# A hybrid backbone step on one core: three tiles of tokens meet all experts in streamed blocks instead of gathering theirs

## The chip, the core and the metric
One NeuronCore of a Trainium2 chip runs the whole step as one program. The metric is the device time of one execution in microseconds. Everything is f32. The engines are PE (TensorE), VectorE (DVE in the rows), ScalarE (ACT), GpSimd (POOL) and SyncE (SP, which issues most loads). SBUF has 128 partitions, and so a tile is 128 tokens.

## The reference, cut to what matters
Two layers (DEPTH = 2) with weights of their own work on two groups: the prompt, 128 tokens (tile 0), and the sample, 512 tokens (tiles 1 to 4). Each layer mixes tokens (attention beside a long convolution) and then runs PEER: each token picks 16 of 16384 experts in each of 8 heads, 128 choices in all.
```python
def _peer(h, wq, sub_keys, u_tab, v_tab):
    q = (xt @ wq).reshape(T, P_HEADS, 2, KEY_HALF)
    s = jnp.einsum('thpk,hpnk->thpn', q, sub_keys).astype(jnp.float32)
    s1, i1 = lax.top_k(s[:, :, 0], P_TOPK)
    s2, i2 = lax.top_k(s[:, :, 1], P_TOPK)
    cand = (s1[..., :, None] + s2[..., None, :]).reshape(T, P_HEADS, P_TOPK * P_TOPK)
    cidx = (i1[..., :, None] * N_KEYS + i2[..., None, :]).reshape(T, P_HEADS, P_TOPK * P_TOPK)
    top, pos = lax.top_k(cand, P_TOPK)
    idx = jnp.take_along_axis(cidx, pos, axis=-1)
    g = jax.nn.softmax(top, axis=-1).astype(h.dtype)
    def block(args):
        x_i, i_i, g_i = args
        u = jnp.take(u_tab, i_i, axis=0)
        a = jax.nn.gelu(jnp.einsum('td,thkd->thk', x_i, u))
        return jnp.einsum('thk,thkd->td', a * g_i, jnp.take(v_tab, i_i, axis=0))
```
An expert is a row u and a row v of 1024 words each. Its output for a token is gelu(x·u) times the gate g times v.

## The kernel before, in words
The order of the work is written out by hand. `phases()` makes three lists of letters, one for the prompt's dense part of layer 0 and one per layer; `follow` (L555) walks the same list on every engine and advances one generator per letter, so that each engine meets the pieces in the same order. PE alone takes some dense pieces earlier (`dense_first`). Between two lists all engines meet (`meet`). The letters are: P, a piece of the prompt's dense part (of layer 1, while the sample is still in layer 0); C and F, modulation and convolution filters; D, a piece of the sample's dense part, whose last pieces are the query products (L1089), scores (L1099) and the sorting into the best 16 of each half (`best_sixteen`, L1831); R0 to R4, pieces of the routing of tile 0 to 4 (`route`, L1930; for tile 1 `route_heads`, L1911, two heads a piece); E, one operation in tile 0's experts; G and V, first gathers and one token pair of the sample's experts.

**Tile 0's experts** go in quads of four: GpSimd gathers the u rows and, apart, the v rows (`gather_half`, L2215, 0.5 MB each), VectorE makes the dots (L1972), ScalarE the tanh (L1425), and VectorE adds weight times v into `eacc` (L1997). They lie beside the sample's dense part.

**The sample's experts** (`expert_step("s", ...)`) gather for each of 4 x 128 choices per layer one row of u and v together for 128 tokens (`gather`, L2229, 1 MB) into eight buffers, four in `gbufs` and four in `arena`. VectorE makes the dot (L1972), ScalarE gelu and a diagonal matrix of the weights (L1435, L1438, L1442, L1459), and PE multiplies the diagonal with the v row in two halves of 512 columns and sums in PSUM (L1152). Some values are added by VectorE instead (L1997). `add_experts` (L2041 to L2047) adds the sum of a tile to x, and in layer 1 `squares` (L1449) and `finish_tile` (L2051) make the final norm. Beside it lie the queries of tiles 2 to 4 (tile 1's come first), the routing of tiles 2 to 4 and of tile 0, and in layer 0 the prompt's dense part of layer 1.

The routing of a tile makes 50 candidates per head (L1872), takes the best 16 (L1881, L1884, L1889), finds their places (L1895, L1897), and turns places into expert numbers by comparing with `iota` and summing (L1951, L1954, L1956; L1922 to L1924 for tile 1); L1909 scales the softmax. SP loads the weights through a ring of 6144 words, in the order of use.

## Time and profile before
| | us |
|---|---|
| median of three runs | 4765.94 |
| the three runs | 4771.3, 4765.48, 4765.94 |
| span of the profiled execution, first to last instruction | 4768.1 |
| PE busy | 3755.3 (79%) |
| VectorE busy | 3240.7 (68%) |
| ScalarE busy | 1557.8 (33%) |
| GpSimd busy | 2123.6 (45%) |
| moved by DMA | 1604.72 MB, 337 GB/s over the span |

The profile is of one execution, whose own time is not told apart from the three; its span lies inside their spread. Busy shares are means over stages that have different limits, so the rows by stage matter more. A busy PE is one with a matmul in flight; its records overlap, so the time of one is longer than the distance to the next.

### The profile page before, as it was taken

What the parts mean: (1) busy time and instruction counts of PE and PEld (TensorE: products, weight loads), DVE (VectorE), ACT (ScalarE), POOL (GpSimd) and SP (SyncE); (2) the same over time, 40 slices, a digit from 0 to 9 for tenths busy, and PEclk for the clock granted to TensorE, in tenths of its full rate; (3) what the DMA queues carried; (4) which work ended last, traced back from release to release, by engine and by line L of the source; (5) the groups of instructions that cost most, each with busy time, mean ns of one, the idle gap of its engine ahead of it and who ended that gap; (6) DMA issues with size and microseconds to landing.
All of it is one profiled execution on the core that took longest, in us unless ns stands there. A gap on an engine that the chain in (4) does not pass through costs nothing.

```text
span 4768.1 us, 42016 instructions
## 1 busy us (share of the span) xinstructions
PE 3755.3 (79%) x12514; PEld 2012.6 (42%) x12514; DVE 3240.7 (68%) x7387; ACT 1557.8 (33%) x4510; POOL 2123.6 (45%) x1771
## 2 busy tenths in 40 slices
PE   7988789796797766767877689989599677777776
PEld 4547465445453232423533256446454233222222
DVE  1323688768798976666567768867789866755554
ACT  2311341001234434434333333100234444444443
POOL 2330265464344434455344356546244444444443
PEclk8989899898899888888988899999799999999999
DMA  7655487676799989999999778867599999999998
GB/s 273 208 209 216 161 278 283 255 284 240 318 416 406 386 338 404 413 410 388 395 419 419 292 257 278 335 211 291 232 381 411 402 406 419 413 416 421 422 421 337
DMA packets 268415, 1604.72 MB, mean 337 GB/s; under 512 B 31686, under 2 KB 34034, under 8 KB 112540
## 3 DMA queue, kind: packets, MB, share of 16 engines
q0 software_dynamic: 234880, 1395.89, 74.0%
q1 hardware_dynamic: 33308, 206.16, 11.2%
q8 instruction: 100, 1.64, 0.1%
q14 instruction: 127, 1.04, 0.1%
HBM read 1590.62 MB, written 11.30 MB: 336 GB/s over the span
## 4 chain that ended last, share of the span: by engine, by line
PE 32%; DMA 30%; DVE 24%; issue 6%; ACT 5%; POOL 4%; SPq 0%; DVEq 0%; ACTq 0%; POOLq 0%
DMA sb_arena<-in_peer_uv,sb_idx 15%; PE ps L1152 11%; DMA sb_gbufs<-in_peer_uv,sb_idx 11%; PE ps L1048 7%; DVE sb_gbufs L1972 5%; DVE sb_arena L1972 3%; DVE sb_eacc L1997 3%; PE ps L1089 2%; PE ps L756 2%; POOL sb_gbufs L2215 2%; PE ps L729 1%; DMA sb_ring<-in_w_oab 1%; ACT sb_small L1438 1%; DVE sb_arena L1954 1%; DVE sb_arena L1956 1%
## 5 line engine op out<-in xcount | busy, mean ns | idle before, releaser
L1152 PE MATMUL ps<-sb_gbufs,sb_dge 128*128 128x512 f32 x1792 | 901.7, 652 | 290.8 <-ACT sb_dge L1459 286.5
L1152 PE MATMUL ps<-sb_arena,sb_dge 128*128 128x512 f32 x1792 | 874.6, 637 | 258.7 <-ACT sb_dge L1459 258.7
L2229 POOL DMA_INDIRECT sb_gbufs<-in_peer_uv,sb_idx x512 | 626.3, 1223 | 907.1 <-PE ps L1152 734.1
L2229 POOL DMA_INDIRECT sb_arena<-in_peer_uv,sb_idx x512 | 618.9, 1209 | 740.6 <-PE ps L1152 616.7
L1972 DVE CUSTOM_DVE_ANT_0 sb_gbufs<-sb_gbufs,sb_keep 128x1024 f32<-128x1024 f32 x512 | 625.2, 1233 | 375.7 <-DMA sb_gbufs<-in_peer_uv,sb_idx 374.3
L1972 DVE CUSTOM_DVE_ANT_0 sb_arena<-sb_arena,sb_keep 128x1024 f32<-128x1024 f32 x512 | 621.9, 1229 | 330.5 <-DMA sb_arena<-in_peer_uv,sb_idx 328.8
L1152 PEld LDWEIGHTS ps<-sb_gbufs,sb_dge 128*128 128x128 f32 x1792 | 356.2, 208 | 797.8 <-ACT sb_dge L1459 406.7
L1152 PEld LDWEIGHTS ps<-sb_arena,sb_dge 128*128 128x128 f32 x1792 | 348.5, 202 | 752.4 <-ACT sb_dge L1459 377.0
L1435 ACT ACTIVATE sb_small<-sb_small 128x2 f32<-128x2 f32 x512 | 104.1, 203 | 1515.1 <-DVE sb_small L1972 1512.8
L2215 POOL DMA_INDIRECT sb_gbufs<-in_peer_uv,sb_idx x256 | 340.6, 1330 | 322.4 <-DVE sb_small L1972 144.7
L2215 POOL DMA_INDIRECT sb_gbufs<-in_peer_uv,sb_idx_v x256 | 334.8, 1308 | 236.5 <-DVE sb_eacc L1997 168.7
L1997 DVE SCALAR_TENSOR_TENSOR sb_eacc<-sb_gbufs,sb_small,sb_eacc 128x1024 f32<-128x1024 f32 x315 | 411.2, 1306 | 27.0 <-DMA sb_gbufs<-in_peer_uv,sb_idx_v 11.6
L1442 ACT ACTIVATE sb_small<-sb_small 128x1 f32<-128x1 f32 x1024 | 340.5, 379 | 49.1 <-ACT sb_small L1438 1.5
L1438 ACT ACTIVATE sb_small<-sb_small 128x1 f32<-128x1 f32 x1024 | 340.3, 379 | 17.2
L1459 ACT ACTIVATE sb_dge<-sb_ident,sb_small 128x128 f32<-128x128 f32 x896 | 317.9, 395 | 16.6
L1972 DVE CUSTOM_DVE_ANT_0 sb_gbufs<-sb_gbufs,sb_h2p 128x1024 f32<-128x1024 f32 x256 | 312.9, 1257 | 7.5 <-DMA sb_gbufs<-in_peer_uv,sb_idx 7.2
L1089 PE MATMUL ps<-sb_hT,sb_ring 128*128 128x128 f32 (+1 forms) x1536 | 309.5, 359 | 6.6 <-DMA sb_ring<-in_w_wq 4.9
L1048 PE MATMUL ps<-sb_hT,sb_ring 128*128 128x128 f32 (+1 forms) x1152 | 264.1, 388 | 26.2 <-DMA sb_ring<-in_w_gb 14.6
L1089 PEld LDWEIGHTS ps<-sb_hT,sb_ring 128*128 128x128 f32 x1536 | 232.8, 205 | 90.6 <-issue 29.1
L1048 PEld LDWEIGHTS ps<-sb_hT,sb_ring 128*128 128x128 f32 x1152 | 165.4, 197 | 127.6 <-issue 120.9
L899 PE MATMUL ps<-sb_hT,sb_ring 128*128 128x128 f32 (+1 forms) x768 | 218.8, 444 | 0.0
L899 PEld LDWEIGHTS ps<-sb_hT,sb_ring 128*128 128x128 f32 x768 | 123.6, 199 | 104.9 <-issue 104.1
(278 smaller groups left out, 4317.2 us busy)
## 6 DMA issues: line engine op xcount, KB each, us to landing
sb_ring<-in_w_wq SPq DMA_DIRECT2D x48, 1024.0 KB, 7.6
sb_keep<-in_w_ada POOLq DMA_DIRECT2D x52, 512.0 KB, 6.1
sb_ring<-in_w_hy SPq DMA_DIRECT2D x24, 1024.0 KB, 8.1
sb_ring<-in_w_oab SPq DMA_DIRECT2D x18, 1024.0 KB, 7.8
sb_ring<-in_w_ga SPq DMA_DIRECT2D x16, 1024.0 KB, 8.1
sb_ring<-in_w_gb SPq DMA_DIRECT2D x16, 1024.0 KB, 8.1
sb_ring<-in_w_out SPq DMA_DIRECT2D x14, 1024.0 KB, 7.9
sb_gbufs<-in_peer_uv,sb_idx POOLq DMA_INDIRECT x768, 10.7
```

Source lines behind the costliest of these rows:

```text
L899: m = pe.matmul(ps[:, b, 0:T], w[:, k, c * 128:c * 128 + 128], v.hT[:, k, 0:T], start=(k == 0), stop=(k == 7))
L1048: m = pe.matmul(ps[:, b, 0:T], lhs, rhs, start=(k == ks[0]), stop=(k == ks[-1]))
L1089: m = pe.matmul(ps[:, b, 0:w1 - w0], w[:, k, (i % 2) * 128:(i % 2) * 128 + 128], v.hT[:, k, w0:w1], start=(k == 0), stop=(k == 7))
L1152: q = pe.matmul(ps[:, c, :], dge[:, b, :], gbuf[b][:, D + c * 512:D + c * 512 + 512], start=(h == 0 and i == 0), stop=(h == HALVES - 1 and ...
L1435: act.activation(dcube[:, q:q + 2], dots[:, q:q + 2], ACT.Square, scale=GELU_A ** 0.5 / GELU_C).then_inc(Z["sq"], 1)
L1438: act.activation(dth[:, i:i + 1], dots[:, i:i + 1], ACT.Tanh, scale=dcube[:, i:i + 1], bias=dots[:, i:i + 1]).then_inc(Z["th_e"], 1)
L1442: act.activation(dw[:, i:i + 1], dth[:, i:i + 1], ACT.Identity, scale=dgate[:, i:i + 1], bias=dgate[:, i:i + 1]).then_inc(Z["w_ready"], 1)
L1459: act.activation(dge[:, q + i, :], ident[:, :], ACT.Copy, scale=dw[:, q + i:q + i + 1]).then_inc(Z["diag"], 1)
L1972: dve.tensor_tensor_reduce(gbuf[b][:, 0:D], gbuf[b][:, 0:D], h2, GELU_C if group == "s" else 1.0, 0.0, ALU.mult, ALU.add, dots[:, q:q + 1] ...
L1997: m = dve.scalar_tensor_tensor(out=eacc, in0=gbuf[b][:, D:2 * D], scalar=dw[:, q:q + 1], in1=eacc, op0=ALU.mult, op1=ALU.add)
L2215: nc.gpsimd.indirect_dma_start(out=gbuf[b][:, c0:c0 + D], out_offset=None, in_=halves, in_offset=bass.IndirectOffsetOnAxis(ap=(idx_v if va ...
L2229: nc.gpsimd.indirect_dma_start(out=gbuf[b], out_offset=None, in_=I["peer_uv"], in_offset=bass.IndirectOffsetOnAxis(ap=idx[:, n + SLOTS:n + ...
```

## The change
Tiles 2, 3 and 4 (`WHOLE`) gather nothing. After all queries a window of work without blocks begins. There the routing of tiles 1 to 4 is made (R1 to R4). For tiles 2 to 4 the numbers of the chosen experts are split into row and column of a 128 x 128 table (VectorE), row, column and gate are transposed on PE (T), and 32 turns per tile (G) build for four tokens at a time the full gate matrix: a one-hot of the rows times a gate-weighted one-hot of the columns. GpSimd makes the row one-hots, for tile 4 half of them; VectorE the others. ScalarE copies the result into a staging buffer and writes it, in 24 pieces of 1 MB per layer, to a tensor `gates` in DRAM. Then 128 blocks (B) follow. Block b holds the 128 experts that end in column b: SP loads their u rows, transposed ahead in the new input `peer_ut`, and their v rows (rows of `peer_uv` that lie 128 rows apart), and every eighth block a chunk of gates. PE multiplies u with 384 tokens, ScalarE and VectorE make gelu, GpSimd multiplies with the gates, and PE multiplies with v, two blocks later, and sums for three tiles in six banks of PSUM. Tile 1 is gathered as tile 0 is, in quads (Q): 8 of 33 steps of quads lie in the window, the others among the blocks. The queries of all four tiles are made together. In layer 0 the prompt's dense part of layer 1 (P) lies in the window, and the prompt's routing (R0) among the blocks. In both layers the functions of the old sample experts go away.
```diff
-        self.parts = [(0, 1), (1, 4)] if self.latent else [(0, 1)]
+WHOLE = (2, 3, 4)
+NW = len(WHOLE) * 128
+BLOCKS = NK
+FOUR = 4
+TURNS = 128 // FOUR
+UVBUFS = 3
+GCHUNK = 8
+ABUFS = 4
+LAG = 2
+QUADS_AHEAD = 8
+def onehots_by_pool(t):
+    return FOUR if t < WHOLE[-1] else FOUR // 2
+def window(layer):
+    route = [[(f"R{t}", 5.5)] * PIECES for t in range(1, TILES)]
+    base = route[0] + route[1]
+    for t in WHOLE:
+        base += [(f"T{t}", 2.0)]
+        gates = [(f"G{t}", 1.4)] * TURNS
+        if t < WHOLE[-1]:
+            for k in range(TURNS):
+                base.append(gates[k])
+                if k % (TURNS // PIECES) == 1:
+                    base.append(route[t][k // (TURNS // PIECES)])
+        else:
+            base += gates
+    others = [("Q", QUADS_AHEAD * UNITS, 0.3, 1.0)]
+    if layer + 1 < DEPTH:
+        others.append(("P", len(GR[0].pace()), 0.0, 0.95))
+    return merged(base, others)
+def dense_experts(layer):
+    base = [("B", 1.0)] * (BLOCKS + LAG)
+    others = [("Q", UNITS * (QUADS + 1 - QUADS_AHEAD), 0.01, 0.94)]
+    if layer + 1 < DEPTH:
+        others.append(("R0", PIECES, 0.3, 0.8))
+    else:
+        others += [("Y0", 1, 0.2, 0.3), ("Y1", 1, 0.96, 0.98)]
+    return merged(base, others)
...
+        out.append(("z", layer, order + window(layer) + dense_experts(layer)))
...
+# SP
+                for i in range(BLOCKS):
+                    if i + 2 < BLOCKS:
+                        u_load(layer, i + 2)
+                    v_load(layer, i)
+                    if i % GCHUNK == 4 and i + 4 < BLOCKS:
+                        g_load(layer, i // GCHUNK + 1)
...
+# PE
+                    for u in range(FOUR):
+                        m = pe.matmul(ps[:, n % 2, u * 128:u * 128 + 128], rows_of[n % 2][:, u, :], columns_of[n % 2][:, u, :], start=True, stop=True)
...
+                for i in range(BLOCKS + LAG):
+                    if i < BLOCKS:
+                        n = BLOCKS * layer + i
+                        claim(i % 2, Z["b_dve"], 2 * n + 2)
+                        pe.wait_ge(*u_arrived(layer, i))
+                        for k in range(KD):
+                            m = pe.matmul(ps[:, i % 2, 0:NW], u_block[i % UVBUFS][:, k, :], h2T[:, k, :], start=(k == 0), stop=(k == 7))
+                        m.then_inc(Z["b_u"], 1)
+                    if i >= LAG:
+                        j = i - LAG
+                        pe.wait_ge(Z["b_a"], BLOCKS * layer + j + 1)
+                        pe.wait_ge(*v_arrived(layer, j))
+                        for w in range(len(WHOLE)):
+                            for c in (0, 1):
+                                m = pe.matmul(ps[:, 2 + 2 * w + c, :], a_block[j % ABUFS][:, w * 128:w * 128 + 128], v_block[j % UVBUFS][:, c * 512:c * 512 + 512],
+                                              start=(j == 0), stop=(j == BLOCKS - 1), skip_group_check=True)
...
+# ScalarE
+                        act.activation(buf, ps[:, i % 2, 0:NW], ACT.Square, scale=GELU_A ** 0.5).then_inc(Z["b_act"], 1)
+                        act.wait_ge(Z["b_dve"], 2 * n + 1)
+                        act.activation(buf, buf, ACT.Tanh, scale=GELU_C).then_inc(Z["b_act"], 1)
...
+# VectorE
+                    for u in range(FOUR):
+                        k = FOUR * i + u
+                        m = dve.tensor_scalar(columns_of[n % 2][:, u, :], iota[:, :], column[:, k:k + 1], weight[:, k:k + 1], ALU.is_equal, ALU.mult)
...
+                    if 1 <= i <= BLOCKS:
+                        n, buf = BLOCKS * layer + i - 1, act_of[(i - 1) % 3]
+                        dve.wait_ge(Z["b_act"], 2 * n + 2)
+                        dve.scalar_tensor_tensor(out=buf, in0=buf, scalar=1.0, in1=ps[:, (i - 1) % 2, 0:NW], op0=ALU.add, op1=ALU.mult).then_inc(Z["b_dve"], 1)
+                    if i < BLOCKS:
+                        n, buf = BLOCKS * layer + i, act_of[i % 3]
+                        dve.wait_ge(Z["b_act"], 2 * n + 1)
+                        dve.scalar_tensor_tensor(out=buf, in0=buf, scalar=1.0, in1=ps[:, i % 2, 0:NW], op0=ALU.add, op1=ALU.mult).then_inc(Z["b_dve"], 1)
...
+# GpSimd
+                    for u in range(onehots_by_pool(t)):
+                        k = FOUR * i + u
+                        m = pool.tensor_scalar(rows_of[n % 2][:, u, :], iota[:, :], row[:, k:k + 1], None, ALU.is_equal)
...
+                        pool.wait_ge(Z["b_dve"], 2 * n + 2)
+                        split = [p.rearrange("p (s t) -> p s t", t=STAGED) for p in (a_block[j % ABUFS], act_of[j % 3])]
+                        pool.tensor_tensor(split[0], split[1], g_chunk[c % 2][:, :, j % GCHUNK * STAGED:(j % GCHUNK + 1) * STAGED], ALU.mult).then_inc(Z["b_a"], 1)
```
The lines that begin with "#" only name the engine whose part follows. Not shown are the loads' waits: `u_load` of block i waits for the first product of block i - 3, `v_load` for the second product of block i - 3, and the first chunk of gates for the last write of gates. On PE a turn of gates waits for the one-hots of both engines, and VectorE and GpSimd run at most two turns ahead of it.

## Rows read from the trace of the kernel before

**Rows 1.** Stage table: busy us and instruction counts of PE, PEld, DVE, ACT, POOL; clock, DMA share, GB/s
```profile
0.00:492.00 492.00, 397.03 (x2343) 254.63 (x2344) 140.84 (x422) 116.68 (x295) 118.90 (x165) 0.87 0.61 222
...
1167.00:2709.00 1542.00, 1139.70 (x3406) 590.37 (x3406) 1144.27 (x2805) 593.19 (x1852) 657.48 (x534) 0.88 0.95 385
...
3371.00:4768.00 1397.00, 1071.53 (x2624) 476.00 (x2624) 937.47 (x2403) 582.72 (x1826) 609.45 (x512) 0.95 0.97 397
```
**Rows 2.** Timeline of PE and ScalarE: start us, us, engine, line (borders of the stages)
```profile
1167.39 3.84 PE L1089 MATMUL ps<-sb_hT,sb_ring 128*128 128x128 f32 x32 [0.90 <-ACT sb_hT L1376]
...
2709.23 1.06 ACT L1197 ACTIVATE sb_arena<-sb_x 128x1024 f32<-128x1024 f32 x1 [5.88 <-DVEq L552]
...
3371.44 3.84 PE L1089 MATMUL ps<-sb_hT,sb_ring 128*128 128x128 f32 x32 [0.79 <-ACT sb_hT L1376]
```
**Rows 3.** The waits (us in total, times, longest), and the stage table of 4250 to 4700
```profile
DVE sb_gbufs L1972 <- DMA sb_gbufs<-in_peer_uv,sb_idx: 381.4, 297, 5.9
...
4250.00:4700.00 450.00, 336.94 (x718) 131.25 (x716) 241.25 (x467) 200.16 (x628) 204.64 (x179) 0.98 1.01 421
```
**Rows 4.** Groups of PE and ScalarE; the chain in order of time; stage table of 3200 to 3283
```profile
L1152 PE MATMUL ps<-sb_gbufs,sb_dge 128*128 128x512 f32 x1792 | 901.7, 652 | 290.8 <-ACT sb_dge L1459 286.5 <-DVE sb_eacc L2041 2.7 <-DVE sb_eacc L2045 1.4
...
L1459 ACT ACTIVATE sb_dge<-sb_ident,sb_small 128x128 f32<-128x128 f32 x896 | 317.9, 395 | 16.6
...
3200.38 82.51 PE ps L1048 x192
...
3502.12 5.16 PE ps L1089 x16
...
3200.00:3283.00 83.00, 82.87 (x193) 36.40 (x192) 52.95 (x76) 5.90 (x14) 54.95 (x39) 1.00 0.77 280
```
**Rows 5.** Groups of instructions by form on VectorE (count, busy us, mean ns, idle before)
```profile
L1972 DVE CUSTOM_DVE_ANT_0 sb_gbufs<-sb_gbufs,sb_h2p 128x1024 f32<-128x1024 f32 x256 | 312.9, 1257 | 7.5 <-DMA sb_gbufs<-in_peer_uv,sb_idx 7.2
...
L1997 DVE SCALAR_TENSOR_TENSOR sb_eacc<-sb_gbufs,sb_small,sb_eacc 128x1024 f32<-128x1024 f32 x315 | 411.2, 1306 | 27.0 <-DMA sb_gbufs<-in_peer_uv,sb_idx_v 11.6 <-DVE sb_eacc L1997 0.5 <-issue 0.3
...
L1798 DVE SCALAR_TENSOR_TENSOR sb_arena<-sb_arena,ps 128x512 f32<-128x512 f32 x28 | 19.2, 687 | 111.7 <-PE ps L1048 92.7 <-issue 19.0
```
**Rows 6.** The same for GpSimd
```profile
L2155 POOL TENSOR_TENSOR sb_x<-sb_x,sb_arena 128x256 f32<-128x256 f32 x40 | 38.9, 973 | 23.5 <-DVE sb_arena L1819 22.9
...
L2149 POOL TENSOR_TENSOR sb_arena<-sb_arena 128x512 f32<-128x512 f32 x16 | 29.4, 1835 | 87.6 <-DVE sb_arena L1798 87.5
...
L2185 POOL TENSOR_TENSOR sb_arena<-sb_gbufs 128x512 f32<-128x512 f32 x16 | 20.2, 1262 | 0.0
...
L2149 POOL TENSOR_TENSOR sb_arena<-sb_arena 128x128 f32<-128x128 f32 x16 | 7.7, 482 | 61.9 <-DVE sb_arena L1798 61.8
```
**Rows 7.** DMA issues with median us to landing, and VectorE's timeline at the end
```profile
spectra<-sb_gbufs POOLq DMA_DIRECT2D x8, 1024.0 KB, 5.2
...
sb_ring<-in_w_qc SPq DMA_DIRECT2D x4, 1536.0 KB, 10.4
...
4756.93 1.23 DVE L2045 TENSOR_TENSOR sb_eacc<-ps,sb_g 128x1024 f32<-128x1024 f32 x1 [7.42 <-PE ps L1152]
```
**Rows 8.** Groups of instructions by form on VectorE: sorting and routing
```profile
L1954 DVE TENSOR_TENSOR sb_arena<-sb_arena 128x800 f32<-128x800 f32 x64 | 60.6, 989 | 1.1
...
L1843 DVE FIND_INDEX8 sb_arena<-sb_arena,ps 128x8 uint32<-128x128 f32 x160 | 44.9, 290 | 0.0
...
L1895 DVE FIND_INDEX8 sb_arena<-sb_arena 128x8 uint32<-128x50 f32 x80 | 14.7, 203 | 0.0
...
L1866 DVE TENSOR_SCALAR sb_arena<-sb_arena 128x128 f32<-128x128 f32 x8 | 2.0, 252 | 0.3
```
**Rows 9.** The same for 1480 to 2709, the lines of the prompt's dense part
```profile
L1798 DVE SCALAR_TENSOR_TENSOR sb_arena<-sb_arena,ps 128x128 f32<-128x128 f32 x16 | 4.4, 288 | 29.0 <-PE ps L1048 21.5 <-ACT sb_arena L1359 7.5
...
L1687 DVE SCALAR_TENSOR_TENSOR sb_arena<-ps,sb_convw,sb_arena 128x127 f32<-128x127 f32 x12 | 4.2, 350 | 30.5 <-ACT sb_arena L1296 30.5
```

More of the change, by code:

```diff
@@ L1159, in route, with quads @@
-            def route(tile, layer):
-                for _ in range(PH // PAIR_HEADS - len(INLINE) if tile == 1 else PIECES):
-                    yield
-            def first_gathers(layer):
-                yield
-            follow(pe, dense, expert_step, route, first_gathers, spectra, modulation, ahead=True)
+            def quads(tile, layer):
+                for _ in range(UNITS * (QUADS + 1)):
+                    yield
+            def route(tile, layer):
+                for _ in range(PIECES):
+                    yield
@@ L1168, in _ @@
+            follow(pe, dense, quads, route, turned, gates_of, blocks, finished, spectra, modulation)
         @block.scalar
@@ L1492, in _ @@
+            follow(act, dense, quads, route, turned, gates_of, blocks, finished, spectra, modulation)
         @block.vector
@@ L2284, in _ @@
                 ada_load(n)
-            follow(pool, dense, expert_step, route, first_gathers, spectra, modulation)
+            follow(pool, dense, quads, route, turned, gates_of, blocks, finished, spectra, modulation)
 EVEN_ODD = np.concatenate([np.arange(0, DEC_SEQ, 2), np.arange(1, DEC_SEQ, 2)])
```

807 lines of the change are left out of this document (387 added, 420 removed).

## The prediction
> **What bounds the kernel now.** I read the stage table first. It has five stretches, three of which stand in the rows: the prompt's dense part (0 to 492 us), the sample's dense part of layer 0 with the prompt's experts beside it (to 1167), the expert stage of layer 0 (to 2709), the dense part of layer 1 (to 3371) and its expert stage (to the end) [rows 1]. The borders come from the timeline: the first query product of each layer starts at 1167.39 and 3371.44 us, and layer 1 begins at 2709.23 [rows 2]. In both expert stages the DMA share is 0.95 and 0.97 while PE is busy for 1140 of 1542 and 1072 of 1397 us. The waits say the same: the dots (L1972) on the buffers in sb_gbufs, half of all, wait 381 us for gathers, and in 4250 to 4700 the DMA share is 1.01 at 421 GB/s [rows 3]. So the expert stages run at the pace of the gathers. One gather is 128 rows of 8 KB, 1.05 MB, so 2.49 us at 421 GB/s; 512 of them are 1275 us of each stage. That is the price the change has to beat: 384 of the 512 go away, 956 us of transfers per layer.
>
> **The blocks.** Each of 128 blocks makes eight products of 384 columns (every expert of the block with 384 tokens) and six of 512 columns (three tiles, two halves). They are f32, and each f32 product stands in the trace as two records: 896 diagonals were made at L1459, each serves two halves, which makes 1792 products, and L1152 has 1792 records on sb_gbufs and as many on sb_arena [rows 4]. The price is there for exactly these shapes: 16 records of 384 columns took 5.16 us (L1089), and 192 records of 512 columns took 82.51 us back to back, 0.430 each [rows 4]. The stretch that holds the latter shows a granted clock of 1.00, the level of 2.4 GHz, and PE busy without a gap, so this is the fast price, with the weight loads hidden. One block: 16 x 0.3225 + 12 x 0.430 = 10.32 us. 128 blocks: **1321 us per layer**. This alone is more than the 1275 us of gathers that set the stage before.
>
> Does something else pace a block? VectorE has two operations of 384 columns that read PSUM (512 columns took 0.687 us at L1798, so 0.6 each [rows 5]) and 200 of tile 1's expert operations over about 121 blocks, 1.65 per block at 1.3 us [rows 5]: 3.4 us of 10.3. ScalarE has two of that length. POOL has one multiply, 384 columns between 0.97 (256) and 1.84 us (512, beside a busy VectorE), and 1.65 gathers of about 1.3: under 4 us [rows 6]. DMA: 1.05 MB for the block, 0.2 MB of gates and 1.65 half gathers of 0.52 MB, 2.1 MB in 10.3 us, 204 GB/s of the 421 seen. The chain from a block's first product to its second (square, vector, tanh, vector, POOL) takes about 7.5 us, most of it waiting behind tile 1's work on VectorE; PE needs it 15.5 us later, after one more first product and two second ones. So I put nothing on top of PE. What is hidden there: tile 1's gathers, dots and sums (about 250 us of VectorE), layer 1's routing of the prompt. Without that cover they would cost 250 us per layer.
>
> Begin and end of the blocks: after the last gate piece a 1 MB write (5.2 us for a spectrum) and the first gate load (1.5 MB; 10.4 us for the weights of that size [rows 7]) must come before the first multiply, about 21 us, of which PE fills 15.5 with three first products: 6 us. After the last product three tiles are added, six operations of 1.23 us [rows 7]: 8 us. In layer 1 three norms and three scalings follow; the old end took 11.2 us from its first sum to the end for one tile [rows 7], so 23 us in all for three. So B0 = 6 + 1321 + 8 = 1335 and B1 = 6 + 1321 + 23 = 1350.
>
> **The queries.** Before, tile 1's queries came first and those of tiles 2 to 4 later beside the experts. Now all four tiles go together: 16 steps of 16 records at 0.430 and eight score records at 0.12 (3.84 us for 32 [rows 2]), 7.8 us. VectorE's sorting is five passes of 0.29 and three loads of 0.09 per tile, 4 x 1.71 = 6.8 us a step [rows 8], hidden except for the last. 16 x 7.8 + 7 = 132, with the copy of h2T on ScalarE (3072 columns) **135 us per layer**.
>
> **The window.** Between queries and blocks, no block can run: gates are needed whole. VectorE's work there is, for one tile's routing, three passes of 0.99 for each of eight heads, 23.7 us, 40 passes over 50 candidates of 0.20 with their loads, 9.8 us, and some 30 small ones of 0.15 to 0.3, 42 us with gaps; four tiles 168 us [rows 8]. One-hots: 4 columns per turn for 96 turns and 2 rows in the last 32 turns, 448 scalar operations of 128x128 at 0.25 (L1866) = 112 us. Eight quads of tile 1: 32 dots of 1.26 and 28 sums of 1.31, with their small ones 85 us [rows 5]. Sum 365 us, all on the path, as VectorE is the busiest engine there. Three turnovers (split, transposes on PE, copy on ScalarE, back to VectorE) add 3 us each. POOL makes four rows per turn for tiles 2 and 3. The trace has no such operation; the nearest are a 128x128 product at 0.482 us and a 128x256 one at 0.973 [rows 6]. I take 0.65, since POOL's 128x512 operation takes 1.262 us at L2185, in the first stretch, and 1.835 at L2149, beside a busier VectorE [rows 6]: 2.6 us a turn, with 0.8 gathers 3.65, against VectorE's 3.4. That adds 16 us. PE's eight records of a turn are 1.0 us, or 1.9 at the lower clock, and ScalarE's copy of 512 columns is shorter: neither decides. **W1 = 390 us** (bounds 330, if one-hots cost 0.17 and POOL is hidden, and 480, if POOL needs 0.97).
> In layer 0 the next layer's prompt part lies in the window too. Its VectorE time is between 27 us (16 sorts) and 141 (all of the first stretch with filters and modulation [rows 1]); I take 90. Before, VectorE waited 60 us at two of its lines (L1687, L1798 [rows 9]); in a queue with the gate turns I take 50. **W0 = 530 us** (430 to 640).
>
> The Trainium skill ("SBUF — State Buffer", section "Who interferes with whom") has a rule against this part: a VectorE instruction in a two-port mode, as an f32 tensor_scalar from SBUF, and GpSimd block each other for the whole instruction, and one with two SBUF inputs contends with GpSimd's reads. By that rule the one-hots of the two engines would go one after the other, 1.0 + 2.6 + 1.0 for the gathers, 4.6 us a turn (an estimate), W1 450. The rows agree in direction only (1.262 against 1.835 [rows 6]); none shows a scalar operation on both engines.
>
> **Sum**, against the profiled span of 4768.1 us. Layer 0 from first query to its end: 135 + 530 + 1335 = 2000 for 1542, +458. Layer 1: 135 + 390 + 1350 = 1875 for 1397, +478. The dense parts with the prompt's experts stay; the weights of layer 1 are now behind the table loads on SP, which are issued about 20 us before the blocks end, so they still arrive in time. 4768 + 936 = 5704. The median of the three runs is 2 us under the span: **5700 us**.
>
> **The rivals.**
> (a) POOL paces the window: one-hots near 0.97 us and gathers slowed, 4.9 us a turn for 64 turns, +80 us per layer: 5860. For it: rows 6. Chance 0.15. By the Trainium skill's rule above ("SBUF — State Buffer") the estimate would be 5820.
> (b) The window is lighter: one-hots at 0.17, POOL hidden, the prompt's part fitting into VectorE's gaps: W1 330, W0 420: 5530. Against it: VectorE's stalls in rows 9. Chance 0.10.
> (c) Blocks run slower than PE. Candidates: the chain over four engines, gathers stalling the dots in VectorE's queue and with them the blocks, or the second half's rows, 128 pieces of 4 KB that lie 1 MB apart in memory, a pattern with no row here. It decides once a block's loads take over 10.3 us on average or one over 25 us (three buffers). At 12 us a block it costs 128 x 1.7 x 2 = 430: 6130. Chance 0.10.
> The Trainium skill ("DMA: Bandwidth & Descriptors", "Latency and other measured facts") gives 207 GB/s for rows 512 KiB apart and 164 for 2 MiB. By that half a megabyte takes about 3 us (an estimate) and (c) would not come from this.
> (d) The other side: the block's products cost less than the records say, for instance if a block's first and second products overlapped in the array. To break even, 256 blocks would have to give back 936 us, so run at 6.7 us instead of 10.3, that is 65% of a price measured on 192 records in a row. Chance 0.01: at 6.0 us a block, 4600.
>
> **How the numbers follow.** Forecast 0.64, (a) 0.15, (b) 0.10, (c) 0.10, (d) 0.01. The range reaches from half of (b) over (a) and the bounds of W0: 5560 to 5950; (c) is left out. Everything but (d) is slower by far more than 0.2% (10 us), about what a measurement of this kernel can tell from no change: slower 0.98, same 0.01, faster 0.01.
>
> **What would show it.** Right: PE busy near 100% at a clock of 1.00 for two stretches of 1320 us, 10.3 us from one block's first product to the next; DMA share near a half there; between them and the queries 530 and 390 us with PE mostly idle, VectorE over 85% busy. Wrong: PE gaps inside the blocks, with POOL or a load as releaser (c); POOL nearly full in the window, and VectorE waiting for products of PE that waits for POOL (a); block pitch under 10 us (d).

## The result and the profile after

The changed kernel takes **5940.9 us**, median of 4 runs (5938.7 to 5944.9), against 4768.6 us (4765.5 to 4780.3) for the one before on the same chip: 1.245 times as long, 95% interval 1.243 to 1.247. The forecast was 5700 us with a range of 5560 to 5950, so the time lies 9 us inside the range's upper end. The span of the profiled execution is 5936.9 us.

The stage table after, whose columns are those of [rows 1]. The stretches are: the prompt's dense part, the dense part of layer 0, queries, window, blocks; then the four of layer 1.
```profile
0.00:495.00 495.00, 399.90 (x2370) 257.83 (x2371) 148.53 (x481) 120.63 (x300) 119.09 (x165) 0.88 0.61 221
495.00:1161.00 666.00, 568.83 (x2037) 342.13 (x2035) 510.41 (x852) 125.93 (x260) 371.22 (x280) 0.93 0.72 261
1161.00:1293.00 132.00, 124.49 (x384) 63.08 (x384) 87.70 (x507) 13.62 (x21) 0.00 (x0) 0.98 0.19 64
1293.00:1992.00 699.00, 389.57 (x1944) 335.63 (x1945) 424.88 (x1311) 148.16 (x236) 314.69 (x410) 0.69 0.40 139
1992.00:3327.00 1335.00, 1321.73 (x3584) 681.49 (x3584) 422.25 (x765) 136.28 (x283) 366.78 (x317) 1.00 0.60 196
3327.00:3994.00 667.00, 578.51 (x2079) 352.12 (x2079) 500.55 (x852) 136.25 (x275) 366.47 (x280) 0.93 0.72 260
3994.00:4126.00 132.00, 124.49 (x384) 63.08 (x384) 79.60 (x497) 12.79 (x18) 0.00 (x0) 0.98 0.12 40
4126.00:4584.00 458.00, 185.51 (x778) 160.53 (x779) 351.64 (x1042) 102.26 (x110) 306.15 (x388) 0.54 0.39 133
4584.00:5937.00 1353.00, 1322.09 (x3584) 681.64 (x3583) 406.85 (x739) 141.22 (x292) 365.75 (x317) 0.99 0.59 193
```
Read it by the share of TensorE. Where the gathers held the expert stages of [rows 1] at a DMA share of 0.95 to 0.97, the blocks now hold them at TensorE: 1322 us busy in each, with a DMA share of 0.6. Each layer's blocks alone cost more than all 1275 us of gathers of a stage before, of which they replace 956. Ahead of them stand two windows in which no engine is full: 699 and 458 us where 530 and 390 were forecast. They are 237 us longer than forecast, and the sum fell short of the span by 233.

The table also says where the 1169 us between the two spans come from. Queries and blocks together take 1467 and 1485 us, 2952 for the 2939 of the two expert stages before: with them the new kernel has spent all that it saved. The 1157 us of the windows are the loss: routing and the prompt's part, which before lay beside the gathers, tile 1's first quads, and the making of the gates, which is new.

The price of the blocks, from TensorE's timeline of the changed kernel at their start in layer 1 (start us, us, engine, line, count, idle before and its releaser):
```profile
4583.78 10.56 PE L1227 MATMUL ps<-sb_keep,sb_arena 128*128 128x384 f32 x32 [0.21 <-issue]
4601.59 7.55 PE L1227 MATMUL ps<-sb_keep,sb_arena 128*128 128x384 f32 x16 [7.25 <-DMA sb_arena<-in_peer_ut]
4608.98 5.31 PE L1237 MATMUL ps<-sb_arena,sb_dge 128*128 128x512 f32 x12
4614.13 5.32 PE L1227 MATMUL ps<-sb_keep,sb_arena 128*128 128x384 f32 x16
4619.29 5.31 PE L1237 MATMUL ps<-sb_arena,sb_dge 128*128 128x512 f32 x12
```
From 4608.98 to 4619.29 is one block: 10.31 us, where the rows of before gave 10.32 [rows 4]. The one gap is at the third block, 7.25 us: its u rows stand in SP's queue behind the first 1.5 MB of gates, whose load waits for the last write of gates.

The waits of the changed kernel over the window of layer 1 (engine and line, releaser, us in total, times, longest):
```profile
PE ps L1214 <- POOL sb_dge L2318: 192.1, 80, 10.5
DVE sb_arena L2049 <- PE ps L1214: 68.8, 25, 11.2
POOL sb_gbufs L2281 <- DVE sb_eacc L2119: 28.9, 12, 5.3
POOL sb_gbufs L2281 <- DVE sb_small L2095: 24.5, 10, 4.4
```
TensorE's gate products (L1214) wait for GpSimd's row one-hots (L2318), VectorE's weighted one-hots (L2049) wait for TensorE, and GpSimd's gathers for tile 1 (L2281) wait for VectorE's dots and sums (L2095, L2119). The two groups of one-hots over the whole kernel:
```profile
L2318 POOL TENSOR_SCALAR sb_dge<-sb_iota,sb_arena 128x128 f32<-128x128 f32 x640 | 448.4, 715 | 515.6 <-ACT sb_arena L1530 482.6
L2049 DVE TENSOR_SCALAR sb_arena<-sb_iota,sb_arena 128x128 f32<-128x128 f32 x768 | 248.7, 403 | 100.6 <-PE ps L1214 89.6
```
They take 0.715 and 0.403 us on average, where 0.65 and 0.25 were taken. How this becomes a slow turn is seen in a stretch of the window of layer 1 on the timeline of all engines:
```profile
4307.83 0.98 DVE L2011 TENSOR_TENSOR sb_arena<-sb_arena,sb_iota 128x800 f32<-128x800 f32 x1
...
4309.73 2.84 POOL L2318 TENSOR_SCALAR sb_dge<-sb_iota,sb_arena 128x128 f32<-128x128 f32 x4
...
4312.62 2.07 PE L1214 MATMUL ps<-sb_arena,sb_dge 128*128 128x128 f32 x8 [2.69 <-POOL sb_dge L2318]
4313.21 0.98 DVE L2013 TENSOR_REDUCE sb_arena<-sb_arena 128x16 f32<-128x800 f32 x1
4314.23 2.67 DVE L2119 SCALAR_TENSOR_TENSOR sb_eacc<-sb_gbufs,sb_small,sb_eacc 128x1024 f32<-128x1024 f32 x2
...
4315.79 2.00 POOL L2281 DMA_INDIRECT sb_gbufs<-in_peer_uv,sb_idx_v  x1 [3.22 <-DVE sb_eacc L2119]
...
4319.07 5.58 POOL L2318 TENSOR_SCALAR sb_dge<-sb_iota,sb_arena 128x128 f32<-128x128 f32 x8
...
4322.40 2.08 PE L1214 MATMUL ps<-sb_arena,sb_dge 128*128 128x128 f32 x8 [7.70 <-POOL sb_dge L2318]
```
A routing piece (L2011 to L2013) holds VectorE from 4307.83 to 4314.19. The sum that frees a gather buffer (L2119) stands behind it, GpSimd's gather waits 3.22 us for that sum, and the next one-hots stand behind the gather. TensorE's next turn comes 9.8 us after the last.

### The profile page after: what moved, and what is told of

Same layout as the page of the kernel before. It is cut to its first block, busy times and chain, and to the rows that moved or that the text cites. A ratio compares the mean times of both kernels' runs of the same rounds, so it can differ in the third digit from the quotient of the medians.

```text
span 5936.9 us, 49482 instructions
## 1 busy us (share of the span) xinstructions
PE 5015.1 (84%) x17140; PEld 2937.5 (49%) x17140; DVE 2932.4 (49%) x7040; ACT 937.1 (16%) x1790; POOL 2210.2 (37%) x2155
## 4 chain that ended last, share of the span: by engine, by line
PE 67%; DVE 14%; POOL 9%; DMA 4%; issue 4%; ACT 2%; SPq 0%; DVEq 0%; ACTq 0%; POOLq 0%
PE ps L1237 22%; PE ps L1227 22%; PE ps L1101 6%; POOL sb_dge L2318 5%; PE ps L1139 5%; POOL sb_gbufs L2281 3%; DVE sb_eacc L2119 2%; PE ps L1214 2%; DVE sb_gbufs L2095 2%; PE ps L809 2%; PE ps L782 1%; DMA sb_gbufs<-in_peer_uv,sb_idx_u 1%; DVE sb_arena L2012 1%; DVE sb_arena L2013 1%; PE ps L952 1%
## 5 line engine op out<-in xcount | busy, mean ns | idle before, releaser
L1227 PE MATMUL ps<-sb_keep,sb_arena 128*128 128x384 f32 x4096 | 1366.6, 487 | 13.4 <-DMA sb_arena<-in_peer_ut 13.2
L2281 POOL DMA_INDIRECT sb_gbufs<-in_peer_uv,sb_idx_v x512 | 663.4, 1296 | 1168.8 <-DVE sb_eacc L2119 1040.1
L2281 POOL DMA_INDIRECT sb_gbufs<-in_peer_uv,sb_idx_u x512 | 637.5, 1245 | 1219.3 <-DVE sb_small L2095 1001.9
L1227 PEld LDWEIGHTS ps<-sb_keep,sb_arena 128*128 128x128 f32 x4096 | 779.8, 190 | 611.8 <-issue 129.5
L1214 PE MATMUL ps<-sb_arena,sb_dge 128*128 128x128 f32 x1536 | 359.7, 411 | 435.6 <-POOL sb_dge L2318 379.9
L1237 PE MATMUL ps<-sb_arena,sb_hT 128*128 128x512 f32 x1536 | 679.7, 592 | 0.0
L2119 DVE SCALAR_TENSOR_TENSOR sb_eacc<-sb_gbufs,sb_small,sb_eacc 128x1024 f32<-128x1024 f32 x508 | 658.1, 1295 | 32.8 <-DMA sb_gbufs<-in_peer_uv,sb_idx_v 6.5
L2318 POOL TENSOR_SCALAR sb_dge<-sb_iota,sb_arena 128x128 f32<-128x128 f32 x640 | 448.4, 715 | 515.6 <-ACT sb_arena L1530 482.6
L1214 PEld LDWEIGHTS ps<-sb_arena,sb_dge 128*128 128x128 f32 x1536 | 313.1, 304 | 488.1 <-POOL sb_dge L2318 434.6
L1237 PEld LDWEIGHTS ps<-sb_arena,sb_hT 128*128 128x128 f32 x1536 | 291.8, 190 | 340.9 <-issue 308.0
L1237 PEld LDWEIGHTS ps<-sb_arena,sb_dge 128*128 128x128 f32 x1536 | 291.8, 190 | 340.1 <-issue 306.1
L2095 DVE CUSTOM_DVE_ANT_0 sb_gbufs<-sb_gbufs,sb_h2p 128x1024 f32<-128x1024 f32 x256 | 314.6, 1261 | 8.2 <-DMA sb_gbufs<-in_peer_uv,sb_idx_u 7.6
L2095 DVE CUSTOM_DVE_ANT_0 sb_gbufs<-sb_gbufs,sb_keep 128x1024 f32<-128x1024 f32 x256 | 307.0, 1219 | 0.7 <-DVE sb_arena L1990 0.4
L2049 DVE TENSOR_SCALAR sb_arena<-sb_iota,sb_arena 128x128 f32<-128x128 f32 x768 | 248.7, 403 | 100.6 <-PE ps L1214 89.6
```

Of the source, the lines that this page charges most:

```text
L1214: m = pe.matmul(ps[:, n % 2, u * 128:u * 128 + 128], rows_of[n % 2][:, u, :], columns_of[n % 2][:, u, :], start=True, stop=True)
L1227: m = pe.matmul(ps[:, i % 2, 0:NW], u_block[i % UVBUFS][:, k, :], h2T[:, k, :], start=(k == 0), stop=(k == 7))
L1237: m = pe.matmul(ps[:, 2 + 2 * w + c, :], a_block[j % ABUFS][:, w * 128:w * 128 + 128], v_block[j % UVBUFS][:, c * 512:c * 512 + 512], star ...
L2049: m = dve.tensor_scalar(columns_of[n % 2][:, u, :], iota[:, :], column[:, k:k + 1], weight[:, k:k + 1], ALU.is_equal, ALU.mult)
L2095: dve.tensor_tensor_reduce(gbuf[b][:, 0:D], gbuf[b][:, 0:D], h2, 1.0, 0.0, ALU.mult, ALU.add, dots[:, q:q + 1]).then_inc(Z["ttr"], 1)
L2119: m = dve.scalar_tensor_tensor(out=eacc, in0=gbuf[b][:, D:2 * D], scalar=dw[:, q:q + 1], in1=eacc, op0=ALU.mult, op1=ALU.add)
```

## The experiments

In each run I compare the windows: W0 and W1 from the end of the queries (132 us after their first product) to the first block product, and the span from the first to the last record of the blocks' first products. In the changed kernel these are 699, 457, 1311.9 and 1313.6 us. Each run but the combination is one execution, and they were made on several chips, on which the kernel before took 4758 to 4775 us. So small differences are read from the windows: in runs whose edit leaves a window alone it came out within 1 us of 699 in layer 0 and at 457 to 459 us in layer 1.

### Quads of tile 1 out of the window
```diff
-QUADS_AHEAD = 8
+QUADS_AHEAD = 0
```


> QUADS_AHEAD 8 -> 0: all of tile 1's dots and sums go among the blocks, none is left in the window. Queue theory (GpSimd's row one-hots stand in its queue behind tile 1's gathers, which wait for VectorE's sums, which stand behind a routing piece): layer 1's window falls from 458 us to about 360 (85 us of VectorE's work and some 50 us of GpSimd's waits go), layer 0's from 699 to about 580; the blocks stay at 1335 and 1353, since VectorE has 2.1 expert operations per block instead of 1.65. Total about 5725. Rival (GpSimd's own one-hot time of 0.72 us each sets the turns): only the gathers' 77 us of GpSimd go, and the turns stay above 4 us: total 5860 or more.

Measured: 5693.2 us; W0 597, W1 316, blocks 1310.3 and 1309.5. The eight quads of a layer cost 102 and 141 us in the windows, more than the 85 us of VectorE's work that I had counted, and nothing in the blocks. The rival's 5860 us falls, and the time is below even the 5725 of the queue theory. No single engine's sum explains it: the work taken out of each is less than the time saved in layer 1. The account of layer 1's window below takes it apart.

### Two row one-hots on GpSimd instead of four
```diff
-    return FOUR if t < WHOLE[-1] else FOUR // 2
+    return FOUR // 2
```


> GpSimd makes two row one-hots per turn for all tiles instead of four for tiles 2 and 3; VectorE makes the other two. If GpSimd's own speed sets the turns: 64 x 2 x 0.72 = 92 us per layer less, total about 5760. If VectorE and the queue behind it do: VectorE gets 128 more operations of 0.30, 38 us per layer, total about 5940 to 6010.

Measured: 5877.5 us; W0 654, W1 430. Between the two expectations. It took 128 one-hots per layer, 92 us at 0.715, off GpSimd and gave 45 and 27 us. VectorE got them: in layer 1's window it is now busy for 375 of 430 us, against 352 of 458, and GpSimd's waits for its dots and sums grow from 53 to 110 us.

### The next layer's prompt part after the gate turns
```diff
-        others.append(("P", len(GR[0].pace()), 0.0, 0.95))
+        others.append(("P", len(GR[0].pace()), 0.9999, 1.0))
```


> Layer 0: the prompt's dense part of layer 1 comes whole after the last gate turn instead of being spread over the window. Then the first part of the window is layer 1's, 458 us, and what follows is the price of the prompt's part by itself. Theory that the mixing costs more than it hides (turns and prompt pieces wait for each other on four in-order queues): the part alone takes under 241 us (the 699 - 458 that it adds now), total under 5940. Rival (its own chain is long, and the mixing hides a good part): it takes 330 us, total about 6030.

Measured: 5952.9 us; W0 721, W1 457. The gates are done at 1756.4 us and the first block product comes at 2018.3: alone the part takes 262 us, against 242 (699 less 457) between the turns. The stage table of this run over nearly all of that stretch:
```profile
1760.00:2015.00 255.00, 192.69 (x1166) 158.05 (x1166) 72.63 (x270) 47.44 (x126) 18.96 (x22) 0.84 0.40 148
```
TensorE is busy for 193 of 255 us and VectorE for 73: this part is a chain of matmuls with hand-overs. Laying it between the turns hides 20 us of it. Neither expectation holds: the part takes more than 241 us, but far less than 330.

### Six of eight first products per block
```diff
-for k in range(KD):  ... stop=(k == 7))
+for k in range(KD - 2):  ... stop=(k == KD - 3))
```


> Leaves out two of the eight products of every block's first stage, so the sums over D are incomplete: 4 records of 0.3225 us, 1.29 us of PE per block. If PE alone paces the blocks, each layer's blocks fall by 128 x 1.29 = 165 us and the total by 330, to 5610, with a distance of 9.03 us from block to block. If the chain over four engines, the loads or VectorE's queue pace them, nothing changes.

Measured: 5616.7 us; blocks 1149.2 and 1149.0, so 163 and 165 us less per layer; the windows stay. The kernel leaves out a quarter of each sum over the 1024 words; only its time is of use. TensorE's group of first products in this run over 2100 to 3100, and the stage table over layer 1's blocks:
```profile
L1227 PE MATMUL ps<-sb_keep,sb_arena 128*128 128x384 f32 x1329 | 446.8, 486 | 0.0
```
```profile
4427.00:5577.00 1150.00, 1142.58 (x3039) 578.19 (x3038) 383.98 (x663) 136.04 (x283) 363.84 (x315) 1.00 0.68 226
```
Four records fewer per block at 0.3225 are 165 us for 128 blocks: the blocks run at TensorE's price to within 1%, and even 9.0 us a block isn't limited by the loads, with a DMA share of 0.68.

### No routing piece between the gate turns
```diff
-    for t in WHOLE: ... base.append(route[t][k // (TURNS // PIECES)])
+    base = route[0] + route[1] + [("T2", 2.0)] + route[2] + [("T3", 2.0)]
+    base += [("G2", 1.4)] * TURNS + route[3] + [("T4", 2.0)]
+    base += [("G3", 1.4)] * TURNS + [("G4", 1.4)] * TURNS
```


> The routing of tiles 3 and 4 no longer stands in pieces between gate turns: its VectorE instructions run in one stretch before the turns they used to be mixed with; the tile 1 quads stay in the window. Theory A (coupling: GpSimd's one-hots stand behind a gather that waits for VectorE, which stands in a routing piece): the turns of tiles 2 and 3, 301 us in layer 1 with the pieces between them, fall to GpSimd's own work there, about 245 us, while the two stretches of routing now cost their own 75 us with nothing beside them: window of layer 1 from 458 to 470-480, total 5950-6000. Theory B (GpSimd's own speed of the one-hots paces the turns whatever stands on VectorE): the turns stay at 4.6 us, the routing is added in full: window of layer 1 about 530, total 6070-6090. Theory C (VectorE's own work paces): the same sum of work in another order, window unchanged at 458, total 5940.

Measured: 5900.7 us (the kernel before: 4758.2 on this chip); W0 651, W1 459. The turns did get faster: from the first to the last gate product of layer 1, 333 us instead of 379, although the routing of tile 4 lies in between. Theory B as I had put it (4.6 us whatever stands on VectorE) falls. What the turns gain, the routing costs in the open: layer 1 is even. That is the unchanged window that theory C (VectorE's sum) had forecast, and better than theory A's 470 to 480; this run alone doesn't rule C out, the one with one weighted one-hot does. In layer 0, where the prompt's part shares the queues too, 48 us are gained.

### Quads late, two row one-hots on GpSimd
The edits of the first two experiments together.

> No quad in the window and GpSimd writes two of the four row one-hots for all tiles. Against the run with the quads after the window alone (5693, layer 1 window 316, turns of 2.31 to 2.4 us). Theory A: without the quads what paces a turn is GpSimd's four one-hots (2.4 to 2.8 us) or TensorE at its lower clock (2.08 plus a hand-over of 0.23), nearly equal, so two one-hots less give 0 to 25 us per layer: total 5640-5690. Theory B (one-hot speed of GpSimd is the cause of the long window): two one-hots less are 1.4 us a turn, 64 turns, 90 us per layer: total about 5520. Theory C (VectorE): two more one-hots for VectorE, 0.6 us a turn, 38 us per layer slower: total about 5770.

Measured: 5663.3 us; W0 560, W1 318. Without quads the two one-hots give nothing in layer 1 (316 before), so there GpSimd doesn't limit the turns any more. In layer 0 they give 37 us, more than the 0 to 25 of theory A; why was not taken apart.

### One row one-hot on GpSimd, the quads in the window
```diff
-                    for u in range(onehots_by_pool(t)):
+                    for u in range(1 if t < WHOLE[-1] else FOUR // 2):
```
Three of the four row one-hots are left out in the turns of tiles 2 and 3, and TensorE reads the first four times (not shown); only the time is of use.

> Leaves out three of the four row one-hots of each turn of tiles 2 and 3 (TensorE reads the first one four times, so these gates are wrong), all else as in the changed kernel, the quads in the window too. It takes 3 x 0.715 = 2.15 us of GpSimd's work out of each turn of 4.6 us, 137 us per layer. Theory B (GpSimd's speed): the window of layer 1 falls from 458 to about 340 and the window of layer 0 from 699 to about 580, total about 5700. Theory A (coupling through the gathers and the sums of tile 1, and routing pieces): most of the wait stays: window of layer 1 410-430, total 5850-5890. Theory C (VectorE): nothing or a few us, total 5930.

Measured: 5817.8 us; W0 620, W1 407. 137 us less for GpSimd are worth 79 and 51 us, in layer 1 and in the total between theories A and B, and nearer to A. The stage table of this run for the window of layer 1 with the last 10 us of the queries, and the waits from 4130 to 4464:
```profile
4047.00:4464.00 417.00, 160.79 (x795) 146.96 (x794) 347.12 (x1089) 101.28 (x110) 172.78 (x196) 0.62 0.44 146
```
```profile
POOL sb_gbufs L2281 <- DVE sb_small L2095: 58.7, 16, 10.3
POOL sb_gbufs L2281 <- DVE sb_eacc L2119: 52.2, 17, 9.4
```
GpSimd's waits for VectorE double, from 53 to 111 us, and VectorE is now busy for 347 of 417 us. By its share it stands right behind GpSimd as the next limit.

### Quads late, no routing piece between the turns
The edits of the first and the fifth experiment together.

> No quad in the window and no routing piece between gate turns. Against the run with the quads after the window alone (5693, layer 1 window 316, its 64 mixed turns with their pieces 188 us): 64 turns at 2.36 us are 151 us and the two stretches of routing 75 us. All theories that let routing lie beside GpSimd's and TensorE's turns expect the window 35 to 40 us longer per layer: layer 1 window 350, total about 5765. If the pieces hid nothing (they only delayed the turns behind them), the window stays at 316 to 320 and the total at 5700. If the pieces disturbed the turns beyond their own length, the window falls below 310.

Measured: 5685.1 us, 80 us below the total expected; W0 555, W1 346. In layer 1 30 us slower than with the pieces mixed in, near the 350 expected: there mixing hides routing. In layer 0 it is 42 us faster, which no theory had said; that is where the total went wrong.

### Four buffers for the row one-hots in layer 1
```diff
+        def row_of(n, layer):
+            return (rows_of + deep_rows)[n % 4] if layer else rows_of[n % 2]
...
-                        pool.wait_ge(Z["g_ps"], n - 1)
+                        pool.wait_ge(Z["g_ps"], n + 1 - back)
```
`back` is 4 in layer 1 from the third turn of a tile on, else 2. Not shown: VectorE and TensorE take the same four buffers in turn.

> In layer 1 GpSimd's row one-hots get four buffers instead of two, so that it may write up to four turns ahead of TensorE; nothing else changes, layer 0 neither. In the changed kernel's turns of tiles 2 and 3 in layer 1 (298 us) GpSimd waits 52 us, for VectorE's products and sums of tile 1, and VectorE waits 77 us, nearly all for the previous turns' matmuls, which wait for GpSimd. Theory A (the two engines wait for each other in turn, through buffers that are two deep): GpSimd's being late for one turn is absorbed, part of both waits goes, and the window of layer 1 falls from 458 to 425-440, total 5905-5925. Theory B (GpSimd's in-order sum of work and waits is what a turn takes; it never waits for a buffer): 0 to 5 us, window 453-458, total 5935.

Measured: 5942.8 us; W1 460, W0 699. The stage table of this run for the window of layer 1:
```profile
4128.00:4588.00 460.00, 183.29 (x777) 158.95 (x777) 352.90 (x1036) 101.14 (x109) 300.17 (x387) 0.54 0.39 133
```
Nothing changed, as theory B had it. In the changed kernel GpSimd had waited for TensorE to free a buffer for only 4.6 us of this window: it never has the time to run ahead, so theory A in the form "they wait for each other through buffers two deep" falls.

### One weighted one-hot on VectorE, the quads in the window
```diff
-                    for u in range(FOUR):
+                    for u in range(3 if t < WHOLE[-1] else 0, FOUR):
```
Three of the four column one-hots are left out in the turns of tiles 2 and 3, and TensorE reads the fourth four times (not shown); only the time is of use.

> Leaves out three of the four weighted column one-hots on VectorE in each turn of tiles 2 and 3 (TensorE reads the fourth one four times, so these gates are wrong), all else as in the changed kernel. It takes 3 x 0.416 x 64 = 80 us of VectorE's work out of each layer's turns, as the run with one row one-hot took 137 us of GpSimd's and gave 51 us (layer 1) and 79 us (layer 0) of it. Theory C (VectorE's sum of work paces the window): window of layer 1 from 458 to 378-385, total about 5780. Theory A (both engines load the turns and wait for each other): about half, window of layer 1 415-430, total 5850-5880. Theory B (GpSimd alone): 0 to 5 us, total 5930.

Measured: 5917.9 us; W0 688, W1 449. 80 us less for VectorE give 11 and 8 us. Theory C (378 to 385) and theory A (415 to 430) fall, and B is near. From the waits of this run, 4180 to 4575:
```profile
PE ps L1214 <- POOL sb_dge L2318: 185.5, 79, 10.2
...
DVE sb_arena L2049 <- PE ps L1214: 109.9, 32, 11.9
POOL sb_gbufs L2281 <- DVE sb_eacc L2119: 23.6, 11, 4.3
POOL sb_gbufs L2281 <- DVE sb_small L2095: 21.7, 10, 4.5
```
What VectorE saves it spends waiting (110 instead of 69 us), behind a TensorE that waits for GpSimd. Beside the run with one row one-hot this settles it: with the quads in the window, GpSimd's queue sets the pace of the turns of tiles 2 and 3, its own work and its waits for VectorE taken together.

### The combination
```diff
-QUADS_AHEAD = 8
+QUADS_AHEAD = 0
-    return FOUR if t < WHOLE[-1] else FOUR // 2
+    return FOUR // 2
+        if layer == 0:
+            base += (route[t] if t < WHOLE[-1] else []) + gates
-        if t < WHOLE[-1]:
+        elif t < WHOLE[-1]:
```


> The combination that the runs so far favour: all quads after the window, two row one-hots on GpSimd and two on VectorE, and in layer 0 alone the routing of tiles 3 and 4 in one stretch ahead of the turns. If the gains of the single edits add up (layer 0 window: 699 less 102 for the quads, less 37 for the two one-hots, less 42 for the routing; layer 1: 318) the windows are 518 and 318 and the total is 5615-5630, a ratio of 1.18 to the kernel before. If the two edits of layer 0 take the same wait away, its window stays at 545-555 and the total at 5650-5660. In both cases the kernel is slower than the one before, since the blocks' 1335 us and 1353 us stand as they are.

Measured: **5633.8 us** (median of 4, 5631.2 to 5645.0), 1.181 times the kernel before (4771.7), interval 1.178 to 1.184; W0 534, W1 315. Between the two expectations in layer 0. It takes back 307 us of the change's 1172. Its windows in the stage table, each with the last 10 us of the queries:
```profile
1296.00:1839.00 543.00, 337.07 (x1955) 292.26 (x1954) 375.93 (x1367) 149.22 (x231) 146.69 (x214) 0.80 0.31 120
3959.00:4284.00 325.00, 139.35 (x795) 124.84 (x795) 297.29 (x1094) 102.22 (x104) 136.81 (x192) 0.71 0.20 80
```
Here VectorE is busy for 297 of 325 us in layer 1: by its share it is now the limit, as the prediction had it for the changed kernel. No run took work off VectorE in this order of the queues, so that is argued, not shown.

### Quads late, the prompt's part after the turns
The edits of the first and the third experiment together.

> All quads after the window, and the next layer's part of the prompt tile in layer 0 after the last gate turn instead of between the turns. With the quads in the window that part took 262 us alone and 242 us between the turns (the window of layer 0 less that of layer 1); with the quads after it 281 us between the turns (597 less 316). Theory D (the part is a chain of TensorE's own 193 us, of 255, and its hand-overs, the same with or without quads beside it): window of layer 0 316 + 262 = 578, total about 5672, so laying it between turns hides nothing of it and costs 19 us, because each engine serves both in a fixed order. Theory E (the quads made it slow, or the turns hide a part of it): alone it takes under 240 us, or the window of layer 0 is over 597.

Measured: 5672.2 us; W0 578, W1 314. Theory D's window and total, to the microsecond; for the total, on another chip, that is partly luck. Alone the part takes 264 us, between the turns 281: with this order of the queues, mixing costs 17 us.

## Why the prediction was right, and where its terms were off

**The direction and the size.** The blocks stood, and they decide that nothing can be won: 1335 us of 1335 forecast, 1353 of 1350, TensorE 1322 of 1321. The queries took 132 of 135. The dense stretches came out at 1828 us (495, 666, 667), 1829 before. With queries and blocks alone the kernel would have been about even (2952 us for 2939); "slower" also needed the windows, which the sum had at 920 us. The two windows miss: 169 and 68 us. With 6 us less for the queries, 3 more for the end and 1 less for the dense parts, 5704 + 237 - 4 = 5937, the span. W0 lies 59 us above its own upper bound of 640, and the total stays in the range only because the range was built to hold rival (a) as well. Right for the blocks, then, and partly luck for the range. The sign "VectorE over 85% busy" didn't come in the windows (425 of 699 us, 352 of 458); the sign of (a), VectorE waiting for products of a TensorE that waits for GpSimd, did.

**Window of layer 1, +68 us: the step that failed is "with 0.8 gathers 3.65".** I had VectorE at 365 us; it was busy for 352. What failed is that VectorE's sum lies on the path and GpSimd adds 16 us. The stage table of the changed kernel, for the turns of tiles 2, 3 and 4 in layer 1:
```profile
4201.00:4349.00 148.00, 65.81 (x262) 56.23 (x260) 100.67 (x285) 33.62 (x36) 122.17 (x156) 0.52 0.43 147
4349.00:4502.00 153.00, 64.34 (x249) 55.18 (x248) 109.63 (x294) 32.89 (x38) 125.41 (x153) 0.50 0.42 144
4502.00:4584.00 82.00, 55.02 (x268) 48.76 (x269) 69.54 (x220) 35.14 (x36) 58.58 (x80) 0.70 0.56 191
```
GpSimd's groups in the turns of tiles 2 and 3 (4204 to 4502, 298 us):
```profile
L2318 POOL TENSOR_SCALAR sb_dge<-sb_iota,sb_arena 128x128 f32<-128x128 f32 x253 | 184.2, 742 | 4.2 <-ACT sb_arena L1530 3.1
L2281 POOL DMA_INDIRECT sb_gbufs<-in_peer_uv,sb_idx_u x28 | 32.8, 1171 | 22.1 <-DVE sb_small L2095 17.4 <-issue 4.7
L2281 POOL DMA_INDIRECT sb_gbufs<-in_peer_uv,sb_idx_v x26 | 29.9, 1148 | 25.9 <-DVE sb_eacc L2119 22.0 <-issue 3.9
```
298 us for 64 turns are 4.66 us: one-hots 2.88, gathers 0.98, idle 0.8. Of the 52 us of idle time 48 are ahead of gathers, 39 of them for VectorE's dots and sums. The forecast's 3.65 had the first at 2.6, the second at 1.04 and the third at nothing. The 1.01 us too little, 64 times, are 65 of the 68 us. So the mechanism of rival (a) decides this part (GpSimd 82% busy, TensorE waiting for it), at a price just under its 4.9 us; not because a one-hot costs 0.97, but because the gathers stand in the same queue. I had counted each queue's work and not who waits in it for whom.

The one-hots' 2.88 us have a part of their own that no count of queues shows. Their line over the whole kernel (shortest, median and longest in ns), and a stretch of tile 3's routing beside tile 2's turns:
```profile
L2318 POOL TENSOR_SCALAR sb_dge<-sb_iota,sb_arena x640: 590/600/2346, 1402.8 to 4581.4; 128x128 f32<-128x128 f32 x160
...
4325.87 7.33 POOL L2318 TENSOR_SCALAR sb_dge<-sb_iota,sb_arena 128x128 f32<-128x128 f32 x8
...
4327.65 0.99 DVE L2011 TENSOR_TENSOR sb_arena<-sb_arena,sb_iota 128x800 f32<-128x800 f32 x1
4328.68 0.99 DVE L2012 TENSOR_TENSOR sb_arena<-sb_arena 128x800 f32<-128x800 f32 x1
```
Most one-hots take 0.60 us, and these eight took 0.92 each. I sorted the 253 of the 298 us by what VectorE ran for most of the time of each. Those that met no instruction of VectorE took 0.595 us on average (69 of them), those beside one of its one-hots 0.608 (66), those beside a reduction of the routing with one input (L2013) 0.605 (11); but those beside a product of the routing with two input tiles (L2011, L2012) took 1.20 (18), and those beside a dot or a sum of tile 1 (L2095, L2119), which also read two tiles, 1.49 (25). The rest met several kinds or one of the rarer ones. Against 0.60 for each, that is about 36 us in the 64 turns (an estimate). So the quads hurt GpSimd three times: by their gathers, by its waits for their buffers, and by slowing the one-hots beside them. With the quads out of the window the mean of a one-hot in these turns fell from 0.742 to 0.687 us; no run isolates this part from the other two.

**Window of layer 0, +169 us.** Some 65 of it are the same price of a turn, taken over from layer 1 and not measured apart. The rest is **the term "I take 90 ... I take 50"** for the next layer's prompt part: 140 forecast, 242 measured. I had priced the part by VectorE, which had 73 us of it. It is TensorE's: 193 us of matmuls in a chain of 262. The rows of the first stretch showed layer 0's part, with filters and modulation, at 397 of 492 us on TensorE [rows 1]; I had read its VectorE column alone. Mixing it with the turns hid 20 us with the quads in the window and cost 17 without them, though TensorE is idle for 309 of the window's 699 us. The likely reason is that each engine takes both kinds of work in one written order, so that a late turn delays the prompt's chain and the chain delays the turn; no run isolates this. Why unmixing the routing helps in layer 0 by 26 to 48 us was not taken apart further.

**What is hidden.** That the blocks hide tile 1's work stood, and more than was asked for: the 16 quads taken out of the two windows fit there too, at no cost. So the place of the quads in the window, not their cost, was worth 248 us in all.

**The other rivals.** (b) didn't come: both windows were longer than forecast, not shorter. (c) fell: half blocks in pieces of 4 KB land in 5.6 us and contiguous ones in 3.3, by the changed kernel's DMA issues, of a pitch of 10.3:
```profile
sb_arena<-in_peer_ut SPq DMA_DIRECT2D x256, 512.0 KB, 3.3
sb_arena<-in_peer_uv SPq DMA_DIRECT2D x256, 512.0 KB, 5.6
```
The Trainium skill ("DMA: Bandwidth & Descriptors", "Latency and other measured facts") made about 3 us of it; the 5.6 us measured decide, and since other transfers run beside them no run here says how much of them is the pitch. (d) fell with the 10.31 us per block.

**The begin of the blocks** cost 7.25 us for 6, by another cause than mine: TensorE didn't wait for the gates but for the third block's u rows, queued behind them.

## What to carry to other kernels

Price the replacement at the rate of the engine that it moves the bound to, from back-to-back rows of the same shapes: that term held to 1%, and showed that nothing could be won. Then ask what lay hidden beside the stage that goes away, and what must be made before the new one can begin: here these were 1157 us of windows. For a stretch in which several engines take turns, don't take the largest sum of work. Write down each in-order queue with what stands in it, and for each instruction whose result it needs: GpSimd, only 82% busy in these turns, still set the pace, because gathers with waits stood ahead of its one-hots. A price also depends on what another engine runs at the time: the same one-hot took 0.60 us or 1.49. Work that has cover elsewhere (here the quads, under 1320 us of TensorE) doesn't belong in such a stretch, and a part that is put there needs a price on every engine it uses.
